# Two weight slots per DMA: 16 KB per partition in place of 8 KB

## What was changed

Two slots that follow each other are stored side by side per partition, and the eight buffers become four double buffers. One DMA fills a double buffer, with 16 KB contiguous per partition in place of 8 KB, once VectorE is done with both of its slots. Both slots wait for the pair's one semaphore. Of the last pair, the first slot is loaded by itself and the second in four chunks, as before. The buffers hold as many bytes as before.

```diff
-        raw = [sb(f"raw{i}", [P, SLOT]) for i in range(RAWS)]
-        araw = [sb(f"araw{i}", [P, SLOT]) for i in range(ADAS)]
-        wbuf = raw + araw
+        pairs = [sb(f"pair{i}", [P, 2 * SLOT]) for i in range((RAWS + ADAS) // 2)]
+        wbuf = [pairs[i // 2][:, i % 2 * SLOT:(i % 2 + 1) * SLOT] for i in range(RAWS + ADAS)]
+        raw, araw = wbuf[:RAWS], wbuf[RAWS:]
...
         def loaded(s):
-            return (w_ld if s >= NPROJ else p_ld)[BUF[s]], 16 * BUF_USES[s]
+            z = s - NPROJ
+            if z == NSPLIT - 2:
+                return last_ld, 16
+            if z >= 0:
+                return pair_ld[BUF[s] // 2], 16 * BUF_USES[s]
+            return p_ld[BUF[s]], 16 * BUF_USES[s]
...
-            for z in range(NSPLIT):
-                s = NPROJ + z
-                if z < ADAS:
-                    sp.wait_ge(ada_acc, N_ADA - ADAS + z + 1)
-                elif z < RAWS + ADAS:
-                    sp.wait_ge(w_used, NPROJ - RAWS + z - ADAS + 1)
+            for p in range(NSPLIT // 2):
+                if p < ADAS // 2:
+                    sp.wait_ge(ada_acc, N_ADA - ADAS + 2 * p + 2)
+                elif p < (RAWS + ADAS) // 2:
+                    sp.wait_ge(w_used, NPROJ - RAWS + 2 * p - ADAS + 2)
                 else:
-                    sp.wait_ge(lo_ok, z - RAWS - ADAS + 1)
-                src = a["w_split"][z]
-                if z == NSPLIT - 1:
+                    sp.wait_ge(lo_ok, 2 * p - RAWS - ADAS + 2)
+                first, src = BUF[NPROJ + 2 * p], a["w_split"][p]
+                if p == NSPLIT // 2 - 1:
+                    sp.dma_start(wbuf[first][:], src[:, 0:SLOT]).then_inc(last_ld, 16)
 
                     for i in range(4):
                         part = slice(i * CH, (i + 1) * CH)
-                        sp.dma_start(wbuf[BUF[s]][:, part], src[:, part]).then_inc(end_ld[i], 16)
+                        sp.dma_start(wbuf[first + 1][:, part], src[:, SLOT + i * CH:SLOT + (i + 1) * CH]).then_inc(end_ld[i], 16)
                     break
-                sp.dma_start(wbuf[BUF[s]][:], src).then_inc(w_ld[BUF[s]], 16)
+                sp.dma_start(pairs[first // 2][:], src).then_inc(pair_ld[first // 2], 16)
...
+    w_split = np.ascontiguousarray(w_split.reshape(NSPLIT // 2, 2, P, SLOT).transpose(0, 2, 1, 3)).reshape(NSPLIT // 2, P, 2 * SLOT)
```

More of the change, by code:

```diff
@@ L268, in program @@
         misc_ps = sem("misc_ps")
-        w_ld = [sem(f"w_ld{i}") for i in range(RAWS + ADAS)]
         p_ld = [sem(f"p_ld{i}") for i in range(RAWS)]
+        pair_ld = [sem(f"pair_ld{i}") for i in range((RAWS + ADAS) // 2)]
+        last_ld = sem("last_ld")
         ada_ld = [sem(f"ada_ld{i}") for i in range(ADAS)]
```

## The computation

```python
mod = silu(c) @ w_ada + b_ada                 # shift, scale, gate, twice
h = rmsnorm(x, g_norm1) * (1 + sc1) + sh1
x = x + gt1 * hybrid_mixer(h, ...)            # w_in, mLSTM heads and windowed attention, then @ w_out
h = rmsnorm(x, g_norm2) * (1 + sc2) + sh2
x = x + gt2 * ((silu(h @ w_gate) * (h @ w_up)) @ w_down)   # D_FF = 5632
return rmsnorm(x, g_final)
```

## Where the time went without the edit

| what | value |
|---|---|
| median of 3 runs | 1005.82 us |
| the profiled execution | 1011.46 us |
| its span, slowest core (core 4) | 1009.9 us |
| spans of the cores | 980.4 to 1009.9 us |
| TensorE busy | 787.3 us (78%) |
| VectorE busy | 694.9 us (69%) |
| ScalarE busy | 401.8 us (40%) |
| moved by the DMA | 312.57 MB, mean 310 GB/s |
| issues of w_split, 1024 KB each | 147, 20.1 us from issue to landing |

### Its profile

The page is one execution under the profiler, slowest core; times in us unless marked ns, Lnnn a source line. Parts: engine busy times, 40 slices in busy tenths (PEclk is TensorE's granted clock), DMA queues, the critical chain, the costliest instruction groups (busy, mean ns, idle before and its releaser), DMA issues.

```text
span 1009.9 us, 9228 instructions; the slowest of 8 cores (980.4 to 1009.9 us)
## 1 busy us (share of the span) xinstructions
PE 787.3 (78%) x2910; PEld 495.0 (49%) x2910; DVE 694.9 (69%) x625; ACT 401.8 (40%) x392; POOL 61.7 (6%) x77
## 2 busy tenths in 40 slices
PE   1458987999999896878687948978677676777777
PEld 1333343346555463456455626656454454555553
DVE  1585775447869084768856947968777777777776
ACT  5400001230100101123135848757666666666663
POOL 1000004008001001000000000000000000000000
PEclk9859987988878789798889979999999999999899
DMA  8999997959998979997999997999999999999992
GB/s 281 303 335 326 343 327 247 292 169 331 295 333 271 340 242 344 340 341 262 320 297 319 342 327 254 337 345 347 322 342 344 325 344 342 344 330 342 343 330 61
DMA packets 44595, 312.57 MB, mean 310 GB/s; under 512 B 4994, under 2 KB 5634, under 8 KB 7810
## 3 DMA queue, kind: packets, MB, share of 16 engines
q1 hardware_dynamic: 36452, 262.96, 77.7%
q0 software_dynamic: 6624, 46.14, 13.9%
q10 hardware_dynamic: 1472, 2.89, 1.2%
HBM read 311.45 MB, written 0.52 MB: 309 GB/s over the span
## 4 chain that ended last, share of the span: by engine, by line
DMA 38%; PE 35%; DVE 14%; issue 7%; ACT 6%; DVEq 0%; ACTq 0%; POOL 0%; SPq 0%; POOLq 0%
DMA raw<-w_split 24%; DMA araw<-w_ada 9%; PE ps L1242 8%; PE ps L1206 7%; DVE w_lo L1015 6%; PE ps L1227 5%; PE ps L1406 4%; ACT w_hi L608 4%; DMA raw<-w_proj 3%; PE ps L1260 2%; DVE acc L748 2%; DVE acc L761 1%; DMA widx<-widx 1%; PE ps L1256 1%; PE ps L1211 1%
## 5 line engine op out<-in xcount | busy, mean ns | idle before, releaser
L1406 PE MATMUL ps<-w_hi,cat 128*128 128x512 f32 x416 | 172.9, 416 | 72.7 <-DVE w_lo L1015 65.0
L1015 DVE TENSOR_TENSOR w_lo<-raw,w_hi 128x2048 fp32r<-128x2048 f32 x72 | 163.8, 2290 | 51.5 <-ACT w_hi L608 51.2
L1015 DVE TENSOR_TENSOR w_lo<-araw,w_hi 128x2048 fp32r<-128x2048 f32 x75 | 170.8, 2290 | 40.4 <-ACT w_hi L608 40.2
L761 DVE SCALAR_TENSOR_TENSOR acc<-araw,csil,acc 128x2048 f32<-128x2048 f32 x60 | 142.1, 2368 | 49.4 <-DMA araw<-w_ada 46.2
L1406 PE MATMUL ps<-w_lo,cat 128*128 128x512 f32 x416 | 165.6, 398 | 0.0
L608 ACT ACTIVATE w_hi<-araw 128x2048 fp32r<-128x2048 f32 x75 | 142.4, 1911 | 56.2 <-DMA araw<-w_split 54.3
L608 ACT ACTIVATE w_hi<-raw 128x2048 fp32r<-128x2048 f32 x72 | 136.9, 1911 | 65.0 <-DMA raw<-w_split 55.7
L1406 PEld LDWEIGHTS ps<-w_hi,cat 128*128 128x128 f32 x416 | 79.8, 192 | 118.1 <-issue 103.6
L1242 PE MATMUL ps<-raw,hw 128*64 128x256 f32 (+1 forms) x384 | 99.4, 424 | 13.6 <-DMA raw<-w_proj 13.6
L1206 PE MATMUL ps<-hT,raw 128*128 128x512 f32 x192 | 93.3, 650 | 19.8 <-DVE hT L814 19.8
L748 DVE SCALAR_TENSOR_TENSOR acc<-araw,csil,acc 128x1024 f32<-128x1024 f32 x60 | 77.0, 1284 | 31.3 <-DMA araw<-w_ada 27.0
(11 more groups left out here) (262 smaller groups left out, 741.8 us busy)
## 6 DMA issues: line engine op xcount, KB each, us to landing
araw<-w_ada SPq DMA_DIRECT2D x96, 1024.0 KB, 13.0
araw<-w_split SPq DMA_DIRECT2D x75, 1024.0 KB, 20.1
raw<-w_split SPq DMA_DIRECT2D x72, 1024.0 KB, 20.1
raw<-w_proj POOLq DMA_DIRECT2D x38, 1024.0 KB, 12.3
raw<-w_proj POOLq DMA_DIRECT2D x8, 768.0 KB, 12.2
xn<-x SPq DMA_DIRECT2D x4, 1024.0 KB, 13.0
hw<-xw SPq DMA_DIRECT2D x1, 2560.0 KB, 16.4
araw<-w_split SPq DMA_DIRECT2D x4, 256.0 KB, 17.2
```

Source lines behind the costliest of these rows:

```text
L761: V.scalar_tensor_tensor(out=dst[:], in0=src[:], scalar=csil[:, k:k + 1], in1=dst[:], op0=ALU.mult, op1=ALU.add).then_inc(ada_acc, 1)
L1015: V.tensor_tensor(w_lo[z % PARTS][:], wbuf[BUF[s]][:], w_hi[z % PARTS][:].bitcast(F32), ALU.subtract)\
L1406: last = pe.matmul(bk[:, 0:CH], stat, w[z % PARTS][:, part], start=(first and k == 0 and w is w_hi), stop=(last_ and k == len(lhs) - 1 and ...
```

## Timing with the edit

Run time went up by 0.91%.

The changed kernel takes 1012.94 us (median of 5 runs, 1011.88 to 1015.97); the kernel before takes 1004.39 us beside it (5 runs, 1002.87 to 1008.5). The ratio is 1.0091, with a 95% interval of 1.0070 to 1.0111: about 8.5 us slower. In some executions the cores of one die run longer at a lower clock; the ratios here leave out those that were clearly so, and where many were, as with the kernels of the experiments, the fastest execution is told beside the fastest of the kernel before.

The account below looks back on a forecast made before the run. The prediction took the DMA to bound the kernel from about 650 to 988 us. It summed 1005.8 + 2 (restart) + 2 (tail) - 2 (fewer issues and completions) to about 1008 us, range 995 to 1016 us.

Parts of the forecast that it names:

- The step that failed: Place of action: from about 650 us to 988 us, where the kernel was said to be bound by the DMA.
- The restart behind the RMSNorm: After the second RMSNorm, a refill waits for two converted slots, so the DMA restarts about 2.2 us later: +2 us.
- The tail: Near the end, the last w_up slot's partner goes first, so it is done 2.3 us later and TensorE follows: +2 us.
- The steady stretch: 702 to 952 us: four pairs are as deep as eight slots, so the DMA, at 338 GB/s, stays fed.
- What larger loads give back: Over 336 us of streaming, fewer issues and completions may give back about 2 us, a guess of half a per cent.
- The three terms of the sum: Restart after the second RMSNorm +2 us, tail near the end +2 us, fewer issues and completions -2 us.
- The rival: In the stream, some 53 ns fixed per packet: 16 KB packets save 7% of 336 us, end near 983 us; faster 0.28.

## Looking back

### Why the prediction came true in direction and fell short in size

The prediction was slower, by about 2 us (1008 us, 995 to 1016); the kernel became slower by about 8.5 us (1012.94 us; ratio 1.0091, 1.0070 to 1.0111), inside the range. That it fell inside says little for the sum: the range is 21 us wide, and the sum lacked its largest term.

**The main cause.** Each slot of weights (1 MB) is converted by ScalarE and VectorE into two parts before TensorE uses it. The change loads two slots with one DMA. These pairs make the weights of w_out and the first ones of w_gate usable later, by two ways: a refill waits until two buffers are free, and the first slot of a pair waits for its partner to land. ScalarE and VectorE convert the 19th slot of the stream, the third of w_gate, before they begin the second RMSNorm, so that slot's landing sets its start, and everything behind moves along. Before, this wait was nearly level with TensorE's last product with w_out (the RMSNorm begins 0.1 to 1.1 us behind it on the 8 cores); with pairs it begins 3.1 to 4.7 us behind it, and that product itself is 2.0 us later. From a core's first conversion, that slot's conversion begins at 62.1 us in place of 56.4 us, and the first conversion behind the RMSNorm at 89.7 us in place of 82.7 us (medians of 8 cores): 7.0 us. With only the first 20 slots loaded one by one again, this was 83.4 us, and the kernel was level with the kernel before (ratio 1.0014, 0.9962 to 1.0065). How much of it would go if the engines converted that slot behind the RMSNorm's first steps was not tested.

**The step that failed** is where the change was said to act, "from about 650 us to 988 us". The prediction took all work ahead of the second RMSNorm as unmoved, and so its sum had no term for it. The cost there is 7.0 us, the largest of all. Refill by two alone, with single landings, already made the first conversion behind the RMSNorm 4.9 us later; landing by two alone 4.6 us; loading only the first 8 slots singly took back some 1.5 us (about 1 us of each can be a difference between chips). The DMA is idle soon after, with full buffers, but that didn't absorb the late start, since the matmuls that lie between need the late slots first.

**The restart behind the RMSNorm**, forecast at +2 us because a refill waits for two conversions, was about right. From the first conversion behind the RMSNorm to the landing of the slot 41 further on, the change takes 1.0 us more. With pairs from the 21st slot on it is 2.6 us more than with single loads from the same storage, and with refill by two alone 2.9 us more than with landing by two alone, each on one chip.

**Inside it, the clock.** On one core TensorE waited 5.47 us in place of 1.13 us for the RMSNorm's first product, and the eight matmuls behind it took 6.19 us in place of 3.62 us, at a granted clock of 0.61 in place of 1.00. In the medians of the 8 cores, 1.3 of the 7.0 us lie behind the RMSNorm's first step. The forecast had no such term.

**The tail**, forecast at +2 us because a slot's partner lands with it and is converted first, was right in kind and size: +2.2 us. But the slot wasn't the last one of w_up, as forecast; it was the one two further on, which VectorE converts before it copies the last product with w_up. From the landing of that slot to the end the median core takes 38.1 us in place of 35.9. All kernels in which both slots of a pair are awaited together have 38.1 us here, and those with single landings 35.9.

**The steady stretch** was forecast to stay fed, as four pairs hold as much as eight slots, and it does, at a DMA share of 1.00 from 652 to 952 us on all cores.

**What larger loads give back** was set too low, "as a guess", at half a per cent or 2 us. The stream went from 340 to 345 GB/s, 1.5%; in pairs of kernels that ran on one chip, 16 KB against 8 KB loads, from 335.6 to 339.4 and from 338.8 to 342.5. Of 300 us of streaming that is 3 to 4.5 us; the 80 slots up to the tail's came 4.0 us faster. The same storage with two loads of 8 KB for each pair had the slow stream again, so it is the size of the load. The three terms of the sum together, forecast +2 us, so came to about -1 us (+1.0, +2.2, -4.0), and what slowed the kernel was the term that the sum did not have. The Trainium skill (DMA: Bandwidth & Descriptors, Specifications) sets the share of one core in its HBM at about 358 GB/s; the traces agree in that no kernel's steady stretch was above it, with 345 GB/s as the highest.

**The rival** that was told, a fixed cost per packet of some 53 ns worth 7% of the stream, was rightly doubted, but not empty. The reason given for the doubt was weak: the stretch with the load of 20 KB per partition held loads of 8 KB beside it. The SyncE queue now shows 0.765 x 16 x 1011.4 us / 25940 = 477 ns for packets of 10.1 KB in the mean, 344 ns for 7.2 KB before. That line leaves some 17 ns per packet (an estimate, from two traces on different cores), about a third of what the short packets of the other queue had suggested.

**What stays open.** A core's time from the first conversion of this stream to its end grew by 6.2 us, the kernel by 8.5 us in the medians. The other 2 us lie ahead of that conversion, or in which core comes last: the cores reach this point between 503 and 527 us in one execution before, and between 513 and 525 us in one after. These two executions differ by only 1.5 us (1011.46 and 1012.94 us), so they can't tell. Open too is why refill by two alone and landing by two alone cost the kernel 9.2 and 9.5 us, as much as both together, when each makes the first conversion behind the RMSNorm later by less.

### What to carry to other kernels

A larger transfer makes two waits coarser at once, for the buffers and for the data; where the DMA streams without a pause, both are hidden, but at the first filling and ahead of each point where the work must drain, both are paid. So if loads are paired at all, pair them only where the stream is steady, though even that brought nothing here (ratio 1.0014, 0.9962 to 1.0065); and look at what stands in an engine's program ahead of a serial stretch: here the conversion of a slot that wasn't needed yet. An idle DMA in the profile isn't slack for what was loaded before it; ask which work needs the late data before the idle time comes.

### What was not expected of the hardware

Loads of 16 KB per partition in place of 8 KB, with the DMA engines busy all the time on all 8 cores, moved 345 in place of 340 GB/s for the change, and 339.4 in place of 335.6 and 342.5 in place of 338.8 GB/s in comparisons within one chip: 1.1 to 1.5%. The same kind of load gave 336 GB/s on one chip and 339 on another. And a wait of TensorE of 5.47 us in place of 1.13 us was followed by eight matmuls that took 2.6 us more, at a granted clock of 0.61 in place of 1.00, so that a delay ahead of a short serial stretch cost more than itself. All 8 cores of the change showed it (waits of 3.9 to 5.5 us, 5.0 to 6.5 us for the eight); of the kernel before, one did (1.91 us, 5.31 us), and the seven others had waits of 0.9 to 1.9 us and 3.62 us.
